# Interleaved MoE slots, and one semaphore for each half of an expert's w13, in a hybrid encoder layer

### Which function is being tuned?

```python
x = x + mixer_block(x, ...)                      # three branches, one input projection
x = x + hier_moe(rms_norm(x, norm_ffn), ...)     # 512 tokens x top 2 = 1024 rows, 32 experts
return rms_norm(x, norm_final)
...
order = jnp.argsort(expert)                      # rows sorted by expert, padded to blocks
def expert_block(args):
    xe, e = args
    return (jax.nn.silu(xe @ w1[e]) * (xe @ w3[e])) @ w2[e]   # w1, w3: 1024 x 512; w2: 512 x 1024
y = jax.ops.segment_sum(yb * slot_w[:, None], slot_tok, num_segments=t + 1)[:t]
```

### What does the change do?

It has two parts. The slots of an item are permuted: the row that had slot q = 8b + a (a, b from 0 to 7) now has slot 8a + b, so that consecutive rows lie 8 partitions apart. The tables that name a slot's number are permuted with it: `to_128` by its access pattern, and `slot_of` and `half_of` by a matmul with a permuted identity (`spread`) and four ScalarE copies, where VectorE wrote them before. Second, each w13 buffer has two semaphores, one for each half; `up` starts on the first half's and waits for the second's after four of its eight k steps.

```diff
-        w13_ld = [sem(f"w13_ld{b}") for b in range(RING)]
+        w13_ld = [[sem(f"w13_ld{b}{h}") for h in range(2)] for b in range(RING)]
...
-                    sp.dma_start(ew13[b][:, k, :, :], w13[e, :, k]).then_inc(w13_ld[b], 16)
+                    sp.dma_start(ew13[b][:, k, :, :], w13[e, :, k]).then_inc(w13_ld[b][h], 16)
...
-                sp.wait_ge(w13_ld[b], 32 * i)
+                sp.wait_ge(w13_ld[b][0], 16 * i)
                 sp.wait_ge(S["m13_half"], done)
                 load13(e, b, 0)
+                sp.wait_ge(w13_ld[b][1], 16 * i)
                 sp.wait_ge(S["m13_done"], done)
                 load13(e, b, 1)
...
+            pe.wait_ge(S["spread_set"], 1)
+            nc.tensor.matmul(mm[1][0][:, 0:RUN], spread[:, :], cst[:, C_SLOT:C_SLOT + RUN],
+                             start=True, stop=True).then_inc(S["slots_ps"], 1)
             pe.wait_ge(S["hot_ready"], 1)
...
                         if before is not None:
                             act_T(1 - s, before)
+                        pe.wait_ge(w13_ld[w][1], turn)
                 last.then_inc(S["m13_done"], 1)
...
-                by_buffer(buf, turn13, w13_ld, lambda s, w: up(s, w, before), s)
+                by_buffer(buf, turn, [w13_ld[b][0] for b in range(RING)], lambda w: up(s, w, before, turn))
...
+            act.wait_ge(S["slots_ps"], 1)
+            act.wait_ge(S["preset_done"], 6)
+            for part, s in ((slice(0, SLOTS), 0), (slice(SLOTS, P), 1)):
+                slots = mm[1][0][part, 0:RUN].rearrange("p (i s) -> p s i", s=2)
+                A(slot_of[part, :], slots[:, s, :], ACT.Copy).then_inc(S["slots_ready"], 1)
+                A(half_of[part, :, :], slots, ACT.Copy, scale=2.0, bias=float(s)).then_inc(S["slots_ready"], 1)
             act.wait_ge(S["exp_wanted"], 1)
...
+            V.tensor_copy(spread[:, :].rearrange("p (s a b) -> p s a b", s=2, b=8),
+                          ident.rearrange("p (s b a) -> p s a b", s=2, b=8)).then_inc(S["spread_set"], 1)
             for part, s in ((slice(0, SLOTS), 0), (slice(SLOTS, P), 1)):
-                TS(to_128[:, part], cst[:, C_Q:C_Q + SLOTS], float(s * SLOTS), None, ALU.add).then_inc(S["preset_done"], 1)
-                slots = cst[part, C_SLOT:C_SLOT + RUN].rearrange("p (i s) -> p s i", s=2)
-                V.tensor_copy(slot_of[part, :], slots[:, s, :]).then_inc(S["preset_done"], 1)
-                TS(half_of[part, :, :], slots, 2.0, float(s), ALU.mult, ALU.add).then_inc(S["preset_done"], 1)
-            dve.wait_ge(S["preset_done"], 10)
+                TS(to_128[:, part].rearrange("p (a b) -> p a b", b=8),
+                   cst[:, C_Q:C_Q + SLOTS].rearrange("p (b a) -> p a b", b=8), float(s * SLOTS), None, ALU.add)\
+                    .then_inc(S["preset_done"], 1)
+            dve.wait_ge(S["preset_done"], 6)
...
+            dve.wait_ge(S["slots_ready"], 4)
             dve.wait_ge(S["rows_ps"], 1)
             step(TTo(filled[:, :], st[1][:, 0:RUNS], slot_of[:, :], ALU.add))
```

More of the change, by code:

```diff
@@ L186, in build @@
         to_128 = small_tile("to_128", [P, P])
+        spread = small_tile("spread", [P, P])
         slot_of = small_tile("slot_of", [P, RUNS])
@@ L237, in build @@
             rows_ready x_rows y_rows x_fetch y_store w_hi_half hp_hi_ready hp_lo_ready gate_scaled
-            value_scaled xg_clear""".split()
+            value_scaled xg_clear
+            spread_set slots_ps slots_ready""".split()
         S = {n: sem(n) for n in names}
@@ L551, in act_T, with up @@
                 last.then_inc(S["eactT_ps"], 1)
-            def up(s, w, before):
+            def up(s, w, before, turn):
                 for k in range(K):
@@ L573, in down, with by_buffer @@
                 last.then_inc(S["y_ps"], 1)
-            def by_buffer(buf, turn, landed, products, s):
+            def by_buffer(buf, turn, landed, products):
                 with pe.If(buf == 0):
                     pe.wait_ge(landed[0], turn)
-                    products(s, 0)
+                    products(0)
                 with pe.Else():
@@ L582, in by_buffer @@
                         pe.wait_ge(landed[1], turn)
-                        products(s, 1)
+                        products(1)
                     with pe.Else():
                         pe.wait_ge(landed[2], turn)
-                        products(s, 2)
+                        products(2)
             def up_item(n, s, before):
                 turn = pe.value_load(tab[0:1, ds(n + T_TURN, 1)], min_val=16, max_val=16 * TURNS)
-                turn13 = pe.snap(turn * 2)
                 buf = pe.value_load(tab[0:1, ds(n + T_BUF, 1)], min_val=0, max_val=RING - 1)
-                by_buffer(buf, turn13, w13_ld, lambda s, w: up(s, w, before), s)
+                by_buffer(buf, turn, [w13_ld[b][0] for b in range(RING)], lambda w: up(s, w, before, turn))
             def down_item(n, s):
@@ L599, in down_item @@
                 pe.wait_ge(S["eactT_ready"], n + 1)
-                by_buffer(buf, turn, w2_ld, down, s)
+                by_buffer(buf, turn, w2_ld, lambda w: down(s, w))
             pe.wait_ge(S["xg_ld"], 16)
@@ L1008, in _ @@
                 turns = (E - b + RING - 1) // RING
-                pool.wait_ge(w13_ld[b], 32 * turns)
+                for h in range(2):
+                    pool.wait_ge(w13_ld[b][h], 16 * turns)
                 pool.wait_ge(w2_ld[b], 16 * turns)
```

### Where does the old version spend its time?

How to read it: one execution, slowest core, us unless ns; L and a number is a source line. 1 busy time by engine, 2 the same in 40 slices (tenths; PEclk the granted TensorE clock), 3 DMA queues, 4 the chain that set the end, 5 groups by cost and what they waited for, 6 DMA issues and landing times.

```text
span 1189.7 us, 14578 instructions
## 1 busy us (share of the span) xinstructions
PE 1095.7 (92%) x4912; PEld 680.7 (57%) x4913; DVE 451.5 (38%) x703; ACT 287.2 (24%) x362; POOL 408.9 (34%) x382
## 2 busy tenths in 40 slices
PE   8999999999999999999999589979999977988880
PEld 5888888888788888888876333323333322322220
DVE  5999998544366135521211711001010100100005
ACT  6323332223445234423231301101111100100012
POOL 5454566456684445454341011111111101111110
PEclk9999999999999999999999689999999989999895
DMA  6222222231232142222256769999999999999945
GB/s 229 100 77 107 106 81 96 106 106 71 106 128 84 71 153 94 106 85 101 106 230 283 285 249 423 425 426 428 425 427 427 427 427 427 427 426 428 427 193 215
DMA packets 32331, 283.75 MB, mean 239 GB/s; under 512 B 6606, under 2 KB 6750, under 8 KB 12976
## 3 DMA queue, kind: packets, MB, share of 16 engines
q1 hardware_dynamic: 25280, 268.94, 55.6%
q0 software_dynamic: 6448, 12.36, 2.8%
q10 hardware_dynamic: 576, 2.10, 0.4%
HBM read 281.26 MB, written 13.63 MB: 248 GB/s over the span
## 4 chain that ended last, share of the span: by engine, by line
PE 69%; DMA 21%; issue 3%; POOL 3%; DVE 2%; ACT 1%; SPq 0%; POOLq 0%; DVEq 0%; ACTq 0%
DMA ew<-in_w 20%; PE mm L354 15%; PE mm L353 15%; PE mm L355 15%; PE mm L558 13%; PE mm L569 5%; POOL w_lo L865 2%; POOL sqv_sum L907 1%; PE tr L543 1%; PE st L472 1%; DVE x_tok L1417 1%; PE st L550 1%; DMA xt<-in_xT 1%; PE mm L393 0%; DMA got<-ys 0%
## 5 line engine op out<-in xcount | busy, mean ns | idle before, releaser
L865 POOL TENSOR_TENSOR w_lo<-w_raw,w_hi 128x512 fp32r<-128x512 f32 x216 | 281.6, 1335 | 241.0 <-ACT w_hi L635 241.0
L558 PE MATMUL mm<-ew,xgT 128*64 128x512 f32 x1152 | 278.2, 628 | 41.6 <-DMA ew<-in_w 37.6
L353 PE MATMUL mm<-h_hi,w_hi 128*128 128x512 f32 x576 | 225.4, 391 | 0.0
L354 PE MATMUL mm<-h_lo,w_hi 128*128 128x512 f32 x576 | 224.3, 389 | 0.0
L355 PE MATMUL mm<-h_hi,w_lo 128*128 128x512 f32 x576 | 224.3, 389 | 0.0
L558 PEld LDWEIGHTS mm<-ew,xgT 128*64 128x64 f32 x1152 | 81.6, 144 | 209.8 <-issue 159.1
L1406 DVE TENSOR_TENSOR eup<-mm,esig 128x256 f32<-128x256 f32 x36 | 15.3, 425 | 413.5 <-ACT esig L814 413.5
L1098 DVE SCALAR_TENSOR_TENSOR tr<-zb_pad,par,tr 128x512 f32<-128x512 f32 x232 | 154.8, 749 | 0.0
L569 PE MATMUL mm<-ew,eactT 128*64 128x512 f32 x576 | 130.8, 596 | 1.8 <-ACT eactT L819 1.0
L635 ACT ACTIVATE w_hi<-w_raw 128x2048 fp32r<-128x2048 f32 x54 | 103.2, 1912 | 111.6 <-PE mm L355 109.1
L353 PEld LDWEIGHTS mm<-h_hi,w_hi 128*128 128x128 f32 x576 | 108.1, 188 | 23.4 <-issue 0.7
(11 more groups left out here) (262 smaller groups left out, 1178.7 us busy)
## 6 DMA issues: line engine op xcount, KB each, us to landing
ew<-in_w SPq DMA_DIRECT2D x96, 2048.0 KB, 29.9
w_raw<-in_stream SPq DMA_DIRECT2D x54, 1024.0 KB, 4.8
w_raw<-in_stream SPq DMA_DIRECT2D x4, 512.0 KB, 8.7
xt<-in_xT SPq DMA_DIRECT2D x4, 512.0 KB, 8.4
x1T<-in_xT POOLq DMA_DIRECT2D x1, 2048.0 KB, 10.7
hs<-h SPq DMA_DIRECT2D x4, 512.0 KB, 5.3
got<-ys SPq DMA_DIRECT2D x4, 512.0 KB, 7.7
got<-ys ACTq DMA_DIRECT2D x4, 512.0 KB, 8.3
```

What stands on the lines that cost most here:

```text
L353: nc.tensor.matmul(acc[:, :], w_hi[s][:, j, k, :], hi[:, k, :], start=(k == 0), stop=False)
L354: nc.tensor.matmul(acc[:, :], w_hi[s][:, j, k, :], lo[:, k, :], start=False, stop=False)
L558: last = nc.tensor.matmul(mm[s][0][j * SLOTS:(j + 1) * SLOTS, :], xgT[:, k, s * SLOTS:(s + 1) * SLOTS], ew13[w][:, k, j, :], start=(k == 0 ...
L865: last = TTo(w_lo[s][:, :, at_k, :], w_raw[s][:, :, at_k, :], w_hi[s][:, :, at_k, :].bitcast(F32), ALU.subtract)
```

### How fast was the old version?

| what | before |
| --- | --- |
| time, median of 3 runs | 1191.75 us (1191.56 to 1192.19) |
| the profiled execution's own time | 1191.56 us |
| its span | 1189.7 us |
| PE busy over the span | 1095.7 us (92%) |
| MoE weight transfers, 96 of 2 MB, issue to landing | median 29.9 us |
| `up` matmuls (line 558) | 278.2 us busy, 41.6 us idle before them, 37.6 of it for weights |
| `down` matmuls (line 569) | 130.8 us busy, 1.8 us idle before them |
| chain that ended last: weight transfers | 20% of the span |

### Faster or slower?

Change in run time: -0.32%.

| what | before | after |
| --- | --- | --- |
| time, median (14 runs each) | 1191.45 us | 1187.99 us |
| ratio after / before, 95% interval | | 0.9968 [0.9958, 0.9978] |
| span of the profiled execution | 1189.7 us | 1186.3 us |
| PE idle for weights before `up`, before `down` | 37.6 us, 0.8 us | 21.8 us, 18.0 us |

What follows compares the result with a forecast made beforehand. Weight transfers on all 16 DMA engines were taken to bound the MoE. Evened engines and half semaphores would start the last `down` 11 to 13 us earlier; less 1 us, that gave 11.5 us and 1180 us, range 1174 to 1187.

Steps and rivals of the forecast that it cites:

- The weights bound the MoE, and an earlier start of `up` buys nothing in the middle: Middle of the MoE: all 16 DMA engines busy at 427 GB/s, so only the transfers' end and what follows count.
- The ragged end comes from the rows, which sit on the first partitions: End of the weight transfers: the 16 us fade comes from row traffic, filled slots being always the first of 64 partitions.
- If an engine serves a block of neighbouring partitions, spreading slots 8 apart evens the engines: 8.7 us: Row gathers and stores: a few engines carry most rows; slots 8 apart even that, ending the transfers 8.7 us earlier.
- Evened, the end of the transfers comes 8.7 us earlier, near 1143.3 us: End of the MoE: the fade's 3.12 MB take 7.3 us at 427 GB/s, ending near 1143.3 instead of 1152.
- With half semaphores the last `down` starts as the last w2 lands, because the first half of `up` is done when the second half arrives: End of the chain: the first 5.07 us of `up` is done early; last `down` starts about 1144 to 1146, not 1157.26.
- its 11 to 13: End of the MoE: us by which the last `down` was to start earlier, with even engines and half semaphores.
- Its list of the work behind the last w13 half: End of the chain: two half `up`s (5.07 and 3.58 us), then the last `down` at 1157.26, 3.65 us long.
- The routing's extra matmul and copies cost little: Routing: they mostly run beside VectorE's chain; 1 us taken off for them and residual unevenness together.
- It ends slower if the fade has another cause than the rows' partitions: Slower case at the MoE's end: nothing is evened and costs are added, some 3 us, 1195 us; chance 0.05.
- The costs feared for that case: New matmul and four copies on the routing's chain, and waits inside `up` lowering the granted clock: some 3 us.
- the forecast's two terms: End of the MoE: evened end of transfers (8.7 us) and half semaphores' earlier last `down`, together 11 to 13 us.

### Why was the prediction wrong?

The forecast was 1180 us, range 1174 to 1187; the time was 1187.99 us.

The main cause of the measured outcome: the whole gain comes from the split semaphores, and the interleave by 8 takes some of it back. With the semaphores alone split the kernel took 1185.44 us against 1191.4; with the interleave alone it took 1192.91 us. With the split, the last `down` starts 0.2 us after the last weights land, instead of 5.0 us. With the slots 8 apart, the stream of weights (from the issue of the first reload to the last landing) lasts 458.7 us instead of 456.9.

*The weights bound the MoE, and an earlier start of `up` buys nothing in the middle.* Right. After the change the DMA engines' mean busy share is 1.01 at 425 to 428 GB/s between 1020 and 1100 us, and with contiguous slots the stream is 456.6 us with the semaphores split and 456.9 without.

*The ragged end comes from the rows, which sit on the first partitions.* Right. It was an inference from the first weights, which stop at once where no rows are gathered. Changing only the partitions of the rows, from 8 apart to 4 apart, cut the spread of the last transfer's 16 completions (read as one from each DMA engine) from 20.1 to 6.6 us.

*If an engine serves a block of neighbouring partitions, spreading slots 8 apart evens the engines: 8.7 us.* This step failed. The condition was taken for blocks of 8, without a row that showed the size of a block. Groups of 4, shared again 32 partitions on, fit the times at which the 16 engines finish the last transfer, before and after the change. With those, an item that is half full and spread by 8 fills the first 4 of every 8 partitions, so every second engine gets nearly all the rows: by the routing's row counts eight engines gather 91 to 102 rows and eight gather 24 to 39. The transfers ended at 1153.19 us, not 1143.3. With the slots 4 apart and the semaphores split the stream is 452.3 us, 4.6 us shorter than before the change and 6.4 us shorter than with the slots 8 apart, and the kernel took 1182.05 us. The Trainium skill's page DMA: Bandwidth & Descriptors, section The descriptor swizzle, gives engine = 8 * (partition >> 6) + ((partition >> 2) & 7) for a transfer to 128 partitions. The runs agree with it for this gather: 20.1 us of spread at stride 8, 6.6 us at stride 4.

*Evened, the end of the transfers comes 8.7 us earlier, near 1143.3 us.* As the price of full evenness this size holds, though no run here was fully even. Before the change the 16 completions of the last transfer have their mean at 1143.9 us, 8.4 us ahead of the last of them. In all six kernels that were run, with slots contiguous, 8 apart or 4 apart and the semaphores split or not, this mean stays between 1142.9 and 1144.5 us; what the placement moves is how far the last completion lies behind it: 10.1 us with the slots 8 apart, 3.6 with the slots 4 apart, where the engines still gather 53 to 75 rows each. So a stride of 4 brought back 4.6 of the 8.7 us, and a stride of 8 none.

*With half semaphores the last `down` starts as the last w2 lands, because the first half of `up` is done when the second half arrives.* Right, and the only step that paid. The last four groups of matmuls start at 1138.05, 1142.93, 1148.35 and 1153.36 us, each on its own transfer. The forecast had put 2 to 4 us of its 11 to 13 on this and the rest on the evened end; the measured lag, from the last landing to the start of the last `down`, fell by 4.8 us. Its list of the work behind the last w13 half left out one `down`, 3.6 us long, which in the kernel before also stood between the two half `up`s and the last `down`; the forecast did not need it, as it took the start from the landing.

*The routing's extra matmul and copies cost little.* The traces show no more: the first reload was issued at 694.42 us with the semaphores alone split and at 694.54 us with the whole change, at 695.40 us before and at 695.70 us with the interleave alone.

*It ends slower if the fade has another cause than the rows' partitions.* The rows' partitions were the cause, yet the interleave evened nothing. The costs feared for that case did not come: the granted clock between 1100 and 1160 us rose from 0.91 before to 0.98 after, with the one long wait in front of the last `up` (4.0 us, and 5.07 us for the 16 matmuls behind it) broken into shorter ones of about 1 us (and 3.65 us for each group of 16). And the split semaphores paid all the same, so the kernel still ended faster, by the smaller of the forecast's two terms.

### What carries over to other kernels?

The stage here was bound by transfers on all DMA engines, and it ended when the most loaded engine did. In such a stage look at how the rate fades at its end, a slope or a plateau at half rate, and at how far the last of a transfer's 16 completions lies behind their mean (8.4 us before): that is an estimate of what even engines would give. Before spreading rows over partitions, find out which partitions share an engine; here slots 4 apart shortened the stream of weights by 4.6 us and slots 8 apart lengthened it by 1.8 us, with the same instructions. Where the last transfers end the kernel, let each piece of work wait for its own piece of data: that took 5 us off the work left behind the last one, and nothing off the middle.

### What did the runs show of the hardware that was not expected?

- Row traffic is a small part of the bytes, and still its placement set the end. From 700 to 1140 us of the kernel before, the queue of the weights (q1) and that of the gathers and stores (q0) show, as packets, MB and share of the 16 engines' time:

```profile
q1 hardware_dynamic: 12325, 179.44, 95.9%
q0 software_dynamic: 5088, 7.80, 4.7%
```

For 4 KB that is 0.15 us of an engine for weights and 0.17 us for rows, so the rows cost about what their bytes do. With 0.15 us for a gathered row of 4 KB and half of it for a stored half row, the row counts give estimated spreads of 19, 23 and 6 us for contiguous slots, 8 apart and 4 apart; measured were 16.8, 20.1 and 6.6. A fit to the completions alone does not tell the two costs apart: 0.15 us for a gathered row with 0.06 for a stored half row fits about as well as 0.2 with 0.03.

- The mean DMA share of 1.01 did not betray the unevenness. A transfer landed 30 us (median) after its issue, about six times the 4.9 us that 2 MB take at 427 GB/s: an engine that is ahead has queued transfers to go on with, which would explain the full share, though no run varied it. In the rate the unevenness showed only at the end, when nothing more was to come: 16.8 us between the first and the last engine before the change, 20.1 us after.
